# Last chunk of feed-forward two as seven block products for both halves, and an earlier start of convolution two

### What is the reference?

```python
def odd_layer(x, g_norm, w_pw1, w_dw, b_dw, g_conv, w_pw2):
    h = rms_norm(x, g_norm)
    z = h @ w_pw1
    y = z[..., :D_MODEL] * jax.nn.sigmoid(z[..., D_MODEL:])
    y = lax.conv_general_dilated(
        y, w_dw[:, None, :].astype(y.dtype), window_strides=(1,),
        padding=[(CONV_WIDTH - 1, 0)], dimension_numbers=('NWC', 'WIO', 'NWC'),
        feature_group_count=D_MODEL) + b_dw
    y = jax.nn.silu(rms_norm(y, g_conv))
    return x + y @ w_pw2

def channel_mixer(x, g_norm, w1, w2):
    h = rms_norm(x, g_norm)
    return x + jnp.square(jax.nn.relu(h @ w1)) @ w2
```

### What was edited?

Three of the four chunks of feed-forward two stay as they were, half by half. The fourth is done behind them for both halves at once: weights and activations are seen as 2 x 2 blocks (output rows by k, and k by half of the tokens), and in place of eight block products there are seven, the terms A11, A12, S2, S3, A22, S1 and S4, once for the layer up and once for the layer down. A term is four products (one for each 128 output channels) of 4 k tiles, 12 matmuls each. GpSimd adds the weights of four of the terms, VectorE the activations of four; results add up in PSUM, and VectorE reads the partial sums. The residual of half 0 is kept in DRAM beside, fetched again and brought to the scale of half 1. Convolution two begins in the second part of the pointwise stage (pw1 of half 1), with 32 of its steps, goes on with 28 in pw2 of half 0, and ends in two chunks of ff1 of half 0. Lines that are only "..." mark what is left out.

```diff
+SOLO = 3
 NBLOCK = ZB + 160
 STAGES = [("wout", 0, WOUT, 8), ("ff0", 0, FF0, 64), ("wout", 1, WOUT, 8), ("pw1", 0, PW1, 16),
           ("ff0", 1, FF0, 64), ("pw1", 1, PW1, 16),
-          ("pw2", 0, PW2, 8), ("ff1", 0, FF1, 64), ("pw2", 1, PW2, 8), ("ff1", 1, FF1, 64)]
+          ("pw2", 0, PW2, 8), ("ff1", 0, FF1, 16 * SOLO), ("pw2", 1, PW2, 8), ("ff1", 1, FF1, 16 * SOLO)]
 FIRST = {}
 _n = 0
...
+STAGE_STEPS = 4 * TERMS
+PAIRED_STAGES = 2 * len(PAIRED)
+PAIRED_STEPS = PAIRED_STAGES * STAGE_STEPS
+READS = {A11: ((0, 0),), A12: ((0, 1),), S2: ((1, 0), (1, 1), (0, 0)), S3: ((0, 0), (1, 0)), A22: ((1, 1),),
+         S1: ((1, 0), (1, 1)), S4: ((0, 1),)}
+SUMS = {S2: 2, S3: 1, S1: 1, S4: 1}
+STARTS = (A11, A12, S1)
+B_SUMS = {S2: 2, S3: 1, A22: 1, S1: 1}
...
+W_TILES = [(g, FF1 + 16 * PAIRED[g // STAGE_STEPS // 2] + 8 * (g // STAGE_STEPS % 2) + g % 4 + 4 * lower, late)
+           for g in range(PAIRED_STEPS) for lower, late in READS[term_of(g)]]
...
+CONV_FIRST, CONV_EARLY = 32, 32 + 28
...
+        def w_source(g):
+            term = term_of(g)
+            if term not in SUMS:
+                return w_tile[tiles_of(g)[0] % W_SLOTS]
+            if term == S2:
+                return w_kept[g % 4]
+            return w_sum[:, summed_apart(g) % SUM_SLOTS]
...
+        def b_block(n, row, col):
+            if n % 2:
+                return lambda j: pair_hid[:, col, 4 * row + j, :]
+            return lambda j: (h_second, h_first)[col][:, 4 * row + j, :]
+        def b_source(v, j):
+            n, term = v // TERMS, v % TERMS
+            if term in (A11, A12):
+                return b_block(n, int(term == A12), 0)(j)
+            if term == S4:
+                return b_block(n, 1, 1)(j)
+            return b_kept[:, j, :] if term == S2 else b_f32[:, 1, b_at(v, j), :]
+        def b_lo_count(v, j):
+            return 4 * (v - 2) + j + 1
 
         @block.sync
...
+                    stream(first, first_block, 8, count)
+                    continue
+                if (name, half) == ("ff1", 1):
...
+                    sp.wait_ge(x_saved, 16)
+                    sp.wait_ge(act_in, 2 * KT)
...
+                    stream(first, first_block, 8, count)
+                    continue
                 stream(first, first_block, 0, count)
...
-                    sp.wait_ge(unit_read, FIRST["ff1", 0] + 64)
-                    sp.dma_start(out_t[:, :, 0:HALF].rearrange("k p n -> p k n"), xt0[:]).then_inc(out_sem, 16)
...
-                sp.wait_ge(unit_read, NUNIT - KT + 1 + k)
-                sp.dma_start(out_t[k, :, HALF:SEQ], xt1[:, k]).then_inc(out_sem, 16)
-            sp.wait_ge(out_sem, 16 * (1 + KT))
+            for n, (g, block_index, late) in enumerate(W_TILES):
+                at = n % W_SLOTS
+                if n < 4:
+                    sp.wait_ge(lo_up, 32 + NUNIT)
+                elif n < W_SLOTS:
...
+                    user = W_TILES[n - W_SLOTS][0]
+                    if term_of(user) in SUMS:
+                        sp.wait_ge(w_summed, sums_through(user))
+                    else:
+                        sp.wait_ge(w_lo, user + 1)
+                sp.dma_start(w_tile[at], weights[block_index][:, 4 * late:4 * late + 4, :]).then_inc(w_tile_in[at], 16)
+            last = PAIRED_STEPS - STAGE_STEPS
+            for term, row, half in ((A12, 0, 1), (A22, 4, 1), (S1, 4, 0), (S4, 0, 0)):
+                for p in range(4):
+                    sp.wait_ge(product_read, last + 4 * term + p + 1)
+                    sp.dma_start(out_t[row + p, :, half * HALF:(half + 1) * HALF], xt[half][:, row + p]
+                                 ).then_inc(out_sem, 16)
+            sp.wait_ge(out_sem, 16 * 2 * KT)
...
                     units(first, 8, OPERAND[name, half][0], act_lo, CREDIT + 8 * half)
+            for g in range(PAIRED_STEPS):
+                v, term, p = g // 4, term_of(g), g % 4
+                pe.wait_ge(w_lo, g + 1)
+                if before_in_bank(g) >= 0:
+                    pe.wait_ge(product_read, before_in_bank(g) + 1)
+                elif term == A11:
+                    pe.wait_ge(unit_read, NUNIT - 3 + p)
+                rows, cols = w_slot(g)
+                for j in range(4):
+                    if v >= 2 and p == 0:
+                        pe.wait_ge(b_lo, b_lo_count(v, j))
+                    k = b_at(v, j)
+                    acc, hi, lo = product_bank(g), w_buf[:, 0, rows, cols][:, j, :], w_buf[:, 1, rows, cols][:, j, :]
+                    start = term in STARTS and j == 0
+                    nc.tensor.matmul(acc, hi, h_buf[:, 0, k, :], start=start, stop=False, skip_group_check=True)
+                    nc.tensor.matmul(acc, hi, h_buf[:, 1, k, :], start=False, stop=False, skip_group_check=True)
+                    mm = nc.tensor.matmul(acc, lo, h_buf[:, 0, k, :], start=False, stop=j == 3, skip_group_check=True)
+                mm.then_inc(product_up, 1)
 
...
+            def sum_weights(g):
+                term, done = term_of(g), sums_through(g - 1)
+                if term not in SUMS:
+                    return
+                tiles = [w_tile[n % W_SLOTS] for n in tiles_of(g)]
+                for n in tiles_of(g):
+                    pool.wait_ge(w_tile_in[n % W_SLOTS], 16 * (n // W_SLOTS + 1))
+                dst = w_source(g)
+                if term != S2 and summed_apart(g) >= SUM_SLOTS:
+                    pool.wait_ge(w_lo, user_of_sum(summed_apart(g) - SUM_SLOTS) + 1)
+                if term == S2:
+                    if g >= STAGE_STEPS:
+                        pool.wait_ge(w_summed, done)
+                    T(dst, tiles[0], tiles[1], ALU.add).then_inc(w_summed, 1)
+                    pool.wait_ge(w_summed, done + 1)
+                    T(dst, dst, tiles[2], ALU.subtract).then_inc(w_summed, 1)
+                elif term == S4:
+                    pool.wait_ge(w_summed, sums_through(g - 16))
+                    T(dst, tiles[0], w_kept[g % 4], ALU.subtract).then_inc(w_summed, 1)
+                else:
+                    T(dst, tiles[0], tiles[1], ALU.subtract if term == S3 else ALU.add).then_inc(w_summed, 1)
+            for at in range(-SUM_AHEAD, PAIRED_STEPS):
+                if at + SUM_AHEAD < PAIRED_STEPS:
+                    sum_weights(at + SUM_AHEAD)
+                g = at + SPLIT_AHEAD
+                if 0 <= g < PAIRED_STEPS:
+                    rows, cols = w_slot(g)
+                    pool.wait_ge(w_hi, g + 1)
+                    T(w_buf[:, 1, rows, cols], w_source(g), w_buf[:, 0, rows, cols].bitcast(F32), ALU.subtract
+                      ).then_inc(w_lo, 1)
 
...
+            def keep_second(i, r):
+                k = 4 * i + r
+                nc.scalar.activation(h_second[:, k, :], flat(xt[1], None, k), ACT.Copy, scale=gflat(G_FF1, k)
+                                     ).then_inc(h_second_up, 1)
 
...
+            def split_weights(g):
+                rows, cols = w_slot(g)
+                if g < 8:
+                    act.wait_ge(unit_up, NUNIT - 3 + g % 4)
+                else:
+                    act.wait_ge(product_up, g - 7)
+                if term_of(g) in SUMS:
+                    act.wait_ge(w_summed, sums_through(g))
+                else:
+                    n = tiles_of(g)[0]
+                    act.wait_ge(w_tile_in[n % W_SLOTS], 16 * (n // W_SLOTS + 1))
+                nc.scalar.activation(w_buf[:, 0, rows, cols], w_source(g), ACT.Copy).then_inc(w_hi, 1)
+            def split_activations(v, j):
+                n, term = v // TERMS, v % TERMS
+                act.wait_ge(product_up, 4 * (v - 1))
+                if term in B_SUMS:
+                    act.wait_ge(b_sum, b_summed(v, j))
+                elif n % 2:
+                    act.wait_ge(pair_square, 16 * (n // 2) + {A11: 0, A12: 4, S4: 8}[term] + j + 1)
+                elif term == S4:
+                    act.wait_ge(h_first_up, KT)
+                else:
+                    act.wait_ge(h_second_up, KT)
+                nc.scalar.activation(h_buf[:, 0, b_at(v, j), :], b_source(v, j), ACT.Copy).then_inc(b_hi, 1)
+            def square_hidden(g):
+                n, term, p = g // STAGE_STEPS, term_of(g), g % 4
+                if n % 2 or term not in (A12, A22, S1, S4):
+                    return
+                at = (A12, A22, S1, S4).index(term)
+                act.wait_ge(pair_relu, 16 * (n // 2) + 4 * at + p + 1)
+                x = pair_hid[:, at // 2, 4 * (at in (1, 2)) + p, :]
+                nc.scalar.activation(x, x, ACT.Square).then_inc(pair_square, 1)
+            for g in range(-SPLIT_AHEAD, PAIRED_STEPS + 1):
+                if g >= 1:
+                    square_hidden(g - 1)
+                v, p = g // 4 + 1, g % 4
+                if v >= 2 and p in (1, 2) and 4 * v < PAIRED_STEPS:
+                    for j in (2 * p - 2, 2 * p - 1):
+                        split_activations(v, j)
+                if g + SPLIT_AHEAD < PAIRED_STEPS:
+                    split_weights(g + SPLIT_AHEAD)
 
...
 
```

(221 more changed lines are left out.)

### Where does the old version spend its time?

The page is one execution under the profiler, slowest core; times in us unless marked ns, Lnnn a source line. Parts: engine busy times, 40 slices in busy tenths (PEclk is TensorE's granted clock), DMA queues, the critical chain, the costliest instruction groups (busy, mean ns, idle before and its releaser), DMA issues.

```text
span 2164.5 us, 31199 instructions
## 1 busy us (share of the span) xinstructions
PE 2130.0 (98%) x10042; PEld 1779.3 (82%) x10042; DVE 1245.9 (58%) x2045; ACT 845.1 (39%) x1290; POOL 1171.0 (54%) x700
## 2 busy tenths in 40 slices
PE   7999899999999999999999999999999999999999
PEld 6887788888888998888888888888888888888887
DVE  6697758888887436377777244367777443111111
ACT  6554564232333653342322334532332443232331
POOL 6865744564654005564655646754655664554653
PEclk9999999999999999999999999999999999999999
DMA  6321112332332103323323232333333333333332
GB/s 212 98 69 50 69 47 72 108 97 90 105 98 78 52 11 99 98 90 104 97 88 107 88 98 78 108 97 98 98 98 98 89 97 127 107 97 98 98 96 90
DMA packets 58545, 199.93 MB, mean 92 GB/s; under 512 B 6704, under 2 KB 6960, under 8 KB 58416
## 3 DMA queue, kind: packets, MB, share of 16 engines
q1 hardware_dynamic: 58272, 198.19, 29.4%
q10 hardware_dynamic: 144, 0.02, 0.0%
HBM read 193.99 MB, written 4.19 MB: 92 GB/s over the span
## 4 chain that ended last, share of the span: by engine, by line
PE 89%; DVE 2%; issue 1%; ACT 1%; POOL 0%; DVEq 0%; ACTq 0%; POOLq 0%
PE psum L630 27%; PE psum L632 27%; PE psum L631 27%; PE psum L805 2%; PE psum L654 2%; PE psum L781 1%; PE psum L782 1%; PE psum L712 0%; PE psum L643 0%; PE psum L637 0%; DVE small L1721 0%; DVE small L1541 0%; PE psum L722 0%; ACT pt_buf L1289 0%; DVE score L1726 0%
## 5 line engine op out<-in xcount | busy, mean ns | idle before, releaser
L973 POOL TENSOR_TENSOR w_buf<-raw,w_buf 128x1024 fp32r<-128x1024 f32 x334 | 812.2, 2433 | 579.2 <-ACT w_buf L1283 568.2
L1283 ACT ACTIVATE w_buf<-raw 128x1024 fp32r<-128x1024 f32 x320 | 337.0, 1053 | 486.6 <-PE psum L632 450.2
L630 PE MATMUL psum<-hid_buf,w_buf 128*128 128x512 f32 x1344 | 525.9, 391 | 0.0
L632 PE MATMUL psum<-hid_buf,w_buf 128*128 128x512 f32 x1344 | 523.3, 389 | 0.0
L631 PE MATMUL psum<-hid_buf,w_buf 128*128 128x512 f32 x1344 | 523.1, 389 | 0.0
L630 PE MATMUL psum<-h_buf,w_buf 128*128 128x512 f32 x1216 | 475.1, 391 | 0.0
L632 PE MATMUL psum<-h_buf,w_buf 128*128 128x512 f32 x1216 | 473.2, 389 | 0.0
L631 PE MATMUL psum<-h_buf,w_buf 128*128 128x512 f32 x1216 | 473.1, 389 | 0.0
L1904 DVE SCALAR_TENSOR_TENSOR psum<-y_buf,wdw,psum 128x512 f32<-128x512 f32 x464 | 314.0, 749 | 0.0
L1883 DVE TENSOR_TENSOR xt<-xt,psum 128x512 f32 (+1 forms) x160 | 109.9, 687 | 331.1 <-PE psum L632 331.0
L631 PEld LDWEIGHTS psum<-hid_buf,w_buf 128*128 128x128 f32 x1344 | 252.5, 188 | 52.8 <-issue 1.0
(11 more groups left out here) (255 smaller groups left out, 2113.4 us busy)
## 6 DMA issues: line engine op xcount, KB each, us to landing
raw<-weights SPq DMA_DIRECT2D x348, 512.0 KB, 3.5
xt<-x_t SPq DMA_DIRECT2D x2, 2048.0 KB, 8.6
x_in<-x_t SPq DMA_DIRECT2D x12, 256.0 KB, 7.0
early<-weights SPq DMA_DIRECT2D x4, 512.0 KB, 7.7
out_t<-xt SPq DMA_DIRECT2D x1, 2048.0 KB, 9.4
out_t<-xt SPq DMA_DIRECT2D x8, 256.0 KB, 2.0
b_tok<-x_t SPq DMA_DIRECT2D x4, 256.0 KB, 5.8
ws<-w_s SPq DMA_DIRECT2D x1, 512.0 KB, 7.3
```

The lines of the kernel that those rows point to most:

```text
L630: nc.tensor.matmul(acc, lhs_hi, rhs_hi, start=first, stop=False)
L632: return nc.tensor.matmul(acc, lhs_lo, rhs_hi, start=False, stop=last)
L973: nc.gpsimd.tensor_tensor(dst_lo, src, dst_hi.bitcast(F32), ALU.subtract).then_inc(done, 1)
L1283: nc.scalar.activation(w_buf[:, 0, :, slot * P:(slot + 1) * P], raw[:, slot % 2], ACT.Copy).then_inc(hi_up, 1)
```

### What were the times without the change?

| what | value |
|---|---|
| time, median of 3 runs | 2167.59 us (2167.36 to 2168.07) |
| span of the profiled execution | 2164.5 us |
| TensorE busy | 2130.0 us, 98% of the span, 10042 matmuls |
| VectorE busy | 1245.9 us, 58% |
| ScalarE busy | 845.1 us, 39% |
| GpSimd busy | 1171.0 us, 54% |
| mean granted clock of TensorE | 0.998 |
| chain of waits | TensorE 89% of the span |

### Faster or slower?

Change in run time: +0.41%.

The changed kernel takes 2176.36 us (median of 5 runs, 2174.91 to 2176.72), against 2167.36 us (2166.46 to 2168.07) before. The ratio is 1.0041, 95% interval 1.0029 to 1.0053: slower by about 9 us, where 19 us less had been forecast.

The account below looks back on a forecast made before the run. TensorE was taken to bound the kernel where the change acts. From 2167.6 us, 21.8 us of removed matmuls were subtracted and 3 us of waits added: 2148.8 us, range 2144.5 to 2158.

Parts of the forecast that it names:

- The removed work: Last chunk of feed-forward two, both halves: TensorE matmuls fall from 174.1 us to 152.3 us, 21.8 us less.
- The price of VectorE's added work: Block products: VectorE's reads, sums and low parts at 0.69 us each, 61 of TensorE's 76 us per 28 products.
- GpSimd's price: Block products: GpSimd's 28 splits and 20 weight sums at about 1.29 us each, 62 of TensorE's 76 us.
- Local overloads: S2's weight sums (GpSimd 15.5 us against 10.9) and A12 (VectorE 13.8 against 10.9); 3 us allowed for waits.
- The earlier convolution: Two remaining convolution chunks: VectorE needs 4.6 us per unit of 5.44 us, so no wait.
- The named way to slower: Each of 14 terms loses 2 us in the VectorE and ScalarE handover: 28 us, about 2174 us; slower overall had 0.06.

### Why was the prediction wrong?

The kernel became 9 us slower because VectorE and GpSimd held each other up on SBUF in the stretch of the seven block products. With one operand of VectorE's 88 activation sums and low parts read from PSUM, and count, order and waits unchanged (so not with the right sums), the kernel took 2147.74 us instead of 2176.36. That is 28.6 us, and the forecast had missed by 27.6.

- **The removed work: right.** Three matmuls of 0.68 us for each of 256 k tiles before and 224 after, 21.8 us less. With the hold-up gone the 56 products took 153.4 us, where 152.3 were forecast.
- **The price of VectorE's added work: the step that failed.** The prediction gave all reads, sums and low parts 0.69 us, which made 61 us of 76 for each layer and left VectorE under TensorE. But 0.69 had been read from operations with one operand in PSUM. A sum or low part has both in SBUF, and so have 12 operations of the first layer's reads, which scale a product in place. Such an operation took 0.64 us in the changed kernel where GpSimd was idle (two in 1.28) and up to 1.78 where it worked, and GpSimd was busy for 147 of the 182 us. VectorE needed 156.85 us for 156 operations; with a PSUM operand in 88 of them it needed 102.48. The count was not at fault: the prediction had 176 in both layers, more than there were.
- **GpSimd's price: too low for the same reason.** 1.29 us were taken; beside VectorE its operations took up to 1.75, and the 24 splits of summed weights fell from 1.66 us on average to 1.34 once VectorE read from PSUM. Leaving out GpSimd's 40 weight sums instead, with VectorE's code untouched, brought VectorE to 127.48 us and the kernel to 2150.25: it is the meeting of the two that costs, not either alone.
- **Local overloads: harmless without the hold-up.** The dense places (S2's weight sums, the activation sums during A12) were given 3 us. In the kernel with the PSUM operands TensorE was busy for 153.22 of 153.40 us, so they cost nothing measurable. In the changed kernel, with GpSimd slowed, TensorE did wait 4.1 us for it at S2's weight sums of the second layer. That the kernel with the PSUM operands came so near the forecast of 2148.8 us is in part luck: the 3 us went unused there, and 2.6 us were lost to what had been put at nothing, 1.1 us in the products as a whole and 1.5 us in the wait of the next point.
- **The earlier convolution: nearly right.** "No wait" was forecast, from a sum for ff1 of half 0 alone; in pw2, for which no sum was made, there is one of 1.5 us, where its first unit waits for the low part of an operand that VectorE's convolution steps now delay. Alone it made the kernel before 2169.32 us, ratio 1.001 (1.000 to 1.0019). In ff1 of half 0 TensorE stayed full, as worked out.
- **The named way to slower came near in time, not in cause.** It had 2 us lost in each handover between VectorE and ScalarE, 2174 us in all. The run with PSUM operands keeps every handover, and TensorE is idle for 0.2 us in the stretch.

The trace of the kernel before already held the price, outside the stretches from which the forecast was made. Near 818 us VectorE adds up squares, both operands in SBUF, of the same shape as a sum or low part. The rows are two of VectorE's additions, then GpSimd's only instruction from 815.67 to 820.35 us (start us, duration us, engine, line, operands):

```profile
816.15 0.68 DVE L1578 TENSOR_TENSOR sq_sum<-sq_sum,sq_ring 128x512 f32<-128x512 f32 x1
...
818.01 2.88 DVE L1578 TENSOR_TENSOR sq_sum<-sq_sum,sq_ring 128x512 f32<-128x512 f32 x1
...
817.66 2.69 POOL L973 TENSOR_TENSOR w_buf<-raw,w_buf 128x1024 fp32r<-128x1024 f32 x1 [1.99 <-ACT w_buf L1283]
```

The same addition took 0.68 us with GpSimd idle and 2.88 us beside a split of GpSimd, and ended 0.54 us after that split. An estimate from these rows would have warned: if the 48 sums and low parts of a layer take turns with GpSimd's 62 us, 48 times 0.68 us more makes 95 us, over TensorE's 76.

The Trainium skill has the rule on its page "SBUF — State Buffer", section "Who interferes with whom": a VectorE instruction with two SBUF inputs contends with a GpSimd instruction that reads SBUF, and one with at most one SBUF input, outside the two-port modes, does not. The traces agree: up to 1.78 us against 0.64 for the one kind, 0.67 to 0.69 either way for the other.

### What carries over to other kernels?

A busy time read from one operation prices another only if their operands lie in the same memories and the same engines work beside them. Look for such a pair in the whole trace, not only in the stage that changes. Before giving VectorE and GpSimd two-operand SBUF work at once, add their times instead of laying them side by side: here one product of 2.72 us on TensorE came to need 3.40 us of VectorE, which alone would have taken about 1.9 (0.60 for the read and two operations of 0.64). Adding GpSimd's two operations of 1.30 to the two of 0.64 gives 3.9 us, somewhat too much but on the safe side. With one operand in PSUM the two ran free of each other; moving one engine's share to another stretch should do the same, but was not tried, and neither was a kernel with the right sums.

### What did the runs show of the hardware?

- VectorE (two SBUF operands, 128x512, f32) and GpSimd (the same) took turns: at full overlap both went at 1.70 to 1.74 us an operation. That is less than the 1.94 us that 1.30 and 0.64 make one after the other, so a part of each still runs beside the other. A VectorE read from PSUM fits in between for nothing: 2.80 and 0.60 us for three operations of VectorE, 3.40 us, or two of GpSimd at 1.70.
- TensorE's granted clock fell while TensorE waited for VectorE. In the windows of after below it is 1.00 with TensorE full, then 0.63 on average over 12 us in which TensorE was busy 6.83 (so its lower level, 1.2 GHz, for most of them), and VectorE had no gap there. It stayed at 1.00 through the whole stretch with the PSUM operands. What the lower clock cost by itself was not tried. The chain of waits runs through VectorE in those 12 us; as an upper estimate, a mean of 0.96 over the 182.1 us of the products is 7 us of work at the full clock.

```profile
2000.00:2010.00 10.00, 10.00 (x46) 8.26 (x45) 9.75 (x11) 2.94 (x5) 5.83 (x5) 1.00 0.56 187
2010.00:2022.00 12.00, 6.83 (x16) 3.85 (x15) 11.90 (x11) 3.34 (x6) 11.92 (x8) 0.63 0.53 178
2022.00:2034.00 12.00, 11.25 (x44) 8.21 (x43) 12.00 (x11) 5.76 (x10) 11.84 (x8) 0.94 0.40 128
```
